# Hybrid diffusion backbone, fp32: order of the launch, of the convolution's first spectra and of modulation blocks changed

### Which function is being tuned?

```python
def ada_params(cond, w, b):
    m = jax.nn.silu(cond) @ w + b
    return jnp.split(m[..., None, :], N_MOD, axis=-1)

def modulate(x, g, shift, scale):
    return rms_norm(x, g) * (1 + scale) + shift

def fft_conv_bidir(u, kern):
    L = u.shape[1]
    n = 2 * L
    u_f = jnp.fft.rfft(u.astype(jnp.float32), n=n, axis=1)
    k_f = jnp.fft.rfft(kern, n=n, axis=0)
    return jnp.fft.irfft(u_f * k_f[None], n=n, axis=1)[:, :L]

def hyena_mix(p, short_w, w1, b1, freq, w2, b2, w3, skip):
    L = p.shape[1]
    p = short_conv(p, short_w)
    x0, x1, v = jnp.split(p, 3, axis=-1)
    u = v * x1
    kern = hyena_kernel(L, w1, b1, freq, w2, b2, w3)
    y = fft_conv_bidir(u, kern).astype(u.dtype) + u * skip
    return x0 * y
...
    def run(s, mod):
        sh1, sc1, g1, sh2, sc2, g2 = mod
        p = modulate(s, norm1, sh1, sc1) @ w_in
        y_h = hyena_mix(p[..., :3 * HY_WIDTH], hy_short, hy_w1, hy_b1, hy_freq, hy_w2, hy_b2, hy_w3, hy_skip)
        y_f = fourier_mix(p[..., 3 * HY_WIDTH:])
        s = s + g1 * (jnp.concatenate([y_h, y_f], axis=-1) @ w_out)
        return s + g2 * swiglu(modulate(s, norm2, sh2, sc2), ffn_wg, ffn_wu, ffn_wd)
```

### What was edited?

It changes the order in which work is issued, the order of loads in `SEQ` and the waits that go with them; no arithmetic is added or removed.

- Launch: xt is loaded after three modulation blocks instead of one. TensorE takes modulation block 1 ahead of the first filter taps and block 2 between the two sets of taps. Its filter products 3 and 4 move behind the columns of the first unit. ScalarE copies them and takes absolute values of the second half of the taps after the first norm's scaling; VectorE waits for fewer copies.
- Convolution: VectorE takes transposed tile 2 after the first product and makes the low part of the first spectrum's real part before tiles 3 to 5. ScalarE makes the first spectrum's high part after four transposed tiles, and the six skip scalings after all of them. `backward(0)` waits for five transposed tiles instead of six. One modulation block moves from behind `backward(5)` to ahead of the last transposes, the others one place forward. VectorE's split of the third output block moves behind the last result.
- Feed-forward: two `oda` blocks are loaded and multiplied ahead of the last down product; two more stand ahead of the norm's mean, one between mean and `norm_wide`, and three instead of five behind.

```diff
--- before.py
+++ after.py
@@ -63,8 +63,9 @@
         seq += [("win", b), ("ada", UNIT + b)]
     seq += [("ada", i) for i in range(UNIT + WIN, ADA)]
     seq += [("wout", b) for b in range(WOUT)]
-    seq += FFN[0:2] + [("oda", i) for i in range(UNIT)] + FFN[2:]
-    seq += [("oin", 0), ("oin", 1)] + [("oda", i) for i in range(UNIT, 2 * UNIT)]
+    seq += FFN[0:2] + [("oda", i) for i in range(UNIT)] + FFN[2:-1]
+    seq += [("oda", UNIT), ("oda", UNIT + 1)] + FFN[-1:]
+    seq += [("oin", 0), ("oin", 1)] + [("oda", i) for i in range(UNIT + 2, 2 * UNIT)]
     seq += [("oin", b) for b in range(2, OWIN)] + [("oout", 0), ("oout", 1)]
     seq += [("oda", i) for i in range(2 * UNIT, 3 * UNIT)] + [("oout", 2), ("oout", 3)]
     return seq
@@ -502,7 +503,7 @@
                 sp.dma_start(raw[:, slot, 0:n], src).then_inc(raw_loaded[slot], 16)
 
             for n, name in enumerate(SEQ):
-                if n == 1:
+                if n == 3:
                     sp.dma_start(xin[:], a["xt"].rearrange("(k p) t -> p k t", p=P)).then_inc(c_x, 16)
                 load(*block_at(n), source(a, name))
             for i in range(NEXP * ROUND_BLOCKS):
@@ -641,11 +642,11 @@
             even_modulation(0)
             pe.wait_ge(f_sin, 1)
             mm(ps[1][0:64, 0:L], w12[0:64, 64:128], sred[:], start=True, stop=True).then_inc(f_ps, 1)
+            even_modulation(1)
             pe.wait_ge(c_tap, 32)
             filter_taps(0)
-            even_modulation(1)
+            even_modulation(2)
             filter_taps(1)
-            even_modulation(2)
             even_modulation(3)
             pe.wait_ge(c_filt, 32)
             filter_spectrum(0, (0, 1))
@@ -656,12 +657,11 @@
             filter_spectrum(0, (2,))
             even_modulation(5)
             norm_wide(0, T, 3)
-            filter_spectrum(0, (3, 4))
             even_modulation(6)
-            pe.wait_ge(setup, 2)
             filter_l1(0)
             even_modulation(7)
             even_columns(0)
+            filter_spectrum(0, (3, 4))
 
             def transpose_u(c):
                 if c == 0:
@@ -717,9 +717,10 @@
             def backward(i):
                 if i == 0:
                     pe.wait_ge(tab_lo, 2)
-                    pe.wait_ge(ut_lo, HT)
+                if i < 2:
+                    pe.wait_ge(ut_lo, HT - 1 + i)
                 else:
-                    pe.wait_ge(m_z, i - 1) if i >= 2 else None
+                    pe.wait_ge(m_z, i - 1)
                 pe.wait_ge(x_im_lo, i + 1)
                 pe.wait_ge(x_re_lo, i + 1)
                 for s in range(2):
@@ -756,6 +757,7 @@
             transpose_u(2)
             transpose_u(3)
             forward(1)
+            even_modulation(UNIT + WIN)
             transpose_u(4)
             transpose_u(5)
             for i in range(HT):
@@ -765,7 +767,8 @@
                     fourier_channels(0)
                     fourier_channels(1)
                 backward(i)
-                even_modulation(UNIT + WIN + i)
+                if i < HT - 1:
+                    even_modulation(UNIT + WIN + i + 1)
             fourier_tokens(0)
             fourier_tokens(1)
             even_columns(2)
@@ -834,14 +837,16 @@
                 ffn_in("gate", pair, 0, ff_silu)
                 ffn_down(pair - 1)
                 ffn_in("up", pair, 2, ff_a)
-            ffn_down(FF_PAIRS - 1)
             pe.wait_ge(oa_read, 1)
             for i in (0, 1):
                 modulation("oda", UNIT + i, 7)
+            ffn_down(FF_PAIRS - 1)
+            for i in (2, 3):
+                modulation("oda", UNIT + i, 7)
             norm_mean(2, ssum, sq[:, (KT - 1) % 2], T, 4, 0)
-            modulation("oda", UNIT + 2, 7)
+            modulation("oda", UNIT + 4, 7)
             norm_wide(2, T, 5)
-            for i in range(3, UNIT):
+            for i in range(5, UNIT):
                 modulation("oda", UNIT + i, 7)
 
 
@@ -1281,11 +1286,13 @@
             filter_copy(1)
             act.wait_ge(setup, 2)
             norm_root(0, T, 7, 104)
-            for n in range(2, 5):
-                filter_copy(n)
+            filter_copy(2)
             through("win", 0)
             even_rows(0)
-            norm_scale(0, sq0, 0, emod, 0, also=lambda d: filter_abs(1) if d == KT - 1 else None)
+            norm_scale(0, sq0, 0, emod, 0)
+            filter_copy(3)
+            filter_copy(4)
+            filter_abs(1)
 
 
             for n, tile in enumerate(WIN_TILES):
@@ -1310,24 +1317,32 @@
                 if n == 2 * WIN - 4:
                     even_rows(1)
 
-            for c in range(HT):
+            def transposed_hi(c):
                 act.wait_ge(ut_ps, c + 1)
                 copy(hhi[:, c], ps[4 + c % 2][:]).then_inc(ut_hi, 1)
-                nc.scalar.activation(u[:, c], u[:, c], ACT.Identity, scale=col("skip", c)).then_inc(skips, 1)
-
-            def result_hi_part(i):
-                act.wait_ge(m_z, i + 1)
-                copy(hhi[:, i], x0c[:, i]).then_inc(m_hi, 1)
-
-            for i in range(HT):
-                if i:
-                    act.wait_ge(m_ps, i)
+
+            def spectrum_hi(i):
                 act.wait_ge(x_im_sum, i + 1)
                 copy(hhi[:, HT + 1], tmp[:, 2]).then_inc(x_im_hi, 1)
                 act.wait_ge(x_re_sum, i + 1)
                 copy(hhi[:, HT], tmp[:, 0]).then_inc(x_re_hi, 1)
-                if i:
-                    result_hi_part(i - 1)
+
+            for c in range(4):
+                transposed_hi(c)
+            spectrum_hi(0)
+            for c in range(4, HT):
+                transposed_hi(c)
+            for c in range(HT):
+                nc.scalar.activation(u[:, c], u[:, c], ACT.Identity, scale=col("skip", c)).then_inc(skips, 1)
+
+            def result_hi_part(i):
+                act.wait_ge(m_z, i + 1)
+                copy(hhi[:, i], x0c[:, i]).then_inc(m_hi, 1)
+
+            for i in range(1, HT):
+                act.wait_ge(m_ps, i)
+                spectrum_hi(i)
+                result_hi_part(i - 1)
                 if 2 <= i < 5:
                     through("wout", i - 2)
             act.wait_ge(x_re_lo, HT)
@@ -1644,6 +1659,8 @@
                 def lo(d):
 
                     dve.wait_ge(n_hi, 8 * n + d + 1)
+                    if n == 0 and d == 4:
+                        dve.wait_ge(f_k, 5)
                     for s, at in enumerate(halves):
                         m = vv.scalar_tensor_tensor(out=hlo[:, d, at], in0=sqb[:, d % 2, at],
                                                     scalar=mod[:, shift + d, s:s + 1],
@@ -1668,7 +1685,7 @@
             dve.wait_ge(emod_made, 1)
             gains(emod, 0, "e_norm1", 0)
             dve.wait_ge(f_l1, 1)
-            dve.wait_ge(f_kcopy, 5)
+            dve.wait_ge(f_k, 3)
             norm_dve(0, xin, sq0, 3, emod, 0)
 
 
@@ -1732,22 +1749,23 @@
                 dve.wait_ge(m_hi, i + 1)
                 vv.tensor_tensor(hlo[:, i], x0c[:, i], hhi[:, i].bitcast(F32), ALU.subtract).then_inc(m_ready, 1)
 
-            for c in range(3):
-                transposed_lo(c)
+            transposed_lo(0)
+            transposed_lo(1)
             products(0)
+            transposed_lo(2)
+            real_lo(0)
             for c in range(3, HT):
                 transposed_lo(c)
-            for i in range(HT):
-                if i:
-                    products(i)
-                    result(i - 1)
+            for i in range(1, HT):
+                products(i)
+                result(i - 1)
                 real_lo(i)
-                if i:
-                    result_lo(i - 1)
-                if 3 <= i:
+                result_lo(i - 1)
+                if 3 <= i < 5:
                     through("wout", i - 3)
             result(HT - 1)
             result_lo(HT - 1)
+            through("wout", 2)
             for q in range(2):
                 dve.wait_ge(m_hi, HT + q + 1)
                 vv.tensor_tensor(hlo[:, HT + q], ps[4 + q][:], hhi[:, HT + q].bitcast(F32),
```

More of the change, by code:

```diff
@@ L1311, in _ @@
                     even_rows(1)
-            for c in range(HT):
+            def transposed_hi(c):
                 act.wait_ge(ut_ps, c + 1)
                 copy(hhi[:, c], ps[4 + c % 2][:]).then_inc(ut_hi, 1)
+            def spectrum_hi(i):
+                act.wait_ge(x_im_sum, i + 1)
+                copy(hhi[:, HT + 1], tmp[:, 2]).then_inc(x_im_hi, 1)
+                act.wait_ge(x_re_sum, i + 1)
+                copy(hhi[:, HT], tmp[:, 0]).then_inc(x_re_hi, 1)
+            for c in range(4):
[4 more added lines that the diff above has]
+            for c in range(HT):
                 nc.scalar.activation(u[:, c], u[:, c], ACT.Identity, scale=col("skip", c)).then_inc(skips, 1)
```

### What does the profiler show before the change?

How to read it: one execution, slowest core, us unless ns; L and a number is a source line. 1 busy time by engine, 2 the same in 40 slices (tenths; PEclk the granted TensorE clock), 3 DMA queues, 4 the chain that set the end, 5 groups by cost and what they waited for, 6 DMA issues and landing times.

```text
span 1840.9 us, 21440 instructions
## 1 busy us (share of the span) xinstructions
PE 1789.8 (97%) x8804; PEld 1440.7 (78%) x8804; DVE 1326.4 (72%) x1301; ACT 995.3 (54%) x904; POOL 60.0 (3%) x59
## 2 busy tenths in 40 slices
PE   6999899999999999998999999999999999999998
PEld 2677777888888868687778888888888888888886
DVE  3544745454554556748889888898898898898987
ACT  2421423221222234556677677776776777777765
POOL 2100212000000020000000000000000000000000
PEclk9999999999999999998999999999999999999999
DMA  9444246222222345265989999999999999999994
GB/s 365 197 176 182 100 175 253 90 115 92 96 87 91 115 179 206 94 250 219 349 330 361 359 352 361 354 357 361 350 368 355 348 364 350 361 360 366 359 356 174
DMA packets 68453, 477.60 MB, mean 259 GB/s; under 512 B 7515, under 2 KB 8892, under 8 KB 11388
## 3 DMA queue, kind: packets, MB, share of 16 engines
q1 hardware_dynamic: 66176, 469.79, 68.2%
q0 software_dynamic: 1248, 4.13, 0.6%
q10 hardware_dynamic: 924, 2.22, 0.4%
HBM read 475.07 MB, written 1.05 MB: 259 GB/s over the span
## 4 chain that ended last, share of the span: by engine, by line
PE 92%; DVE 4%; ACT 1%; issue 1%; DMA 1%; POOL 0%; ACTq 0%; DVEq 0%; POOLq 0%
PE ps L552 11%; PE ps L554 11%; PE ps L1085 11%; PE ps L553 11%; PE ps L1087 11%; PE ps L1086 11%; PE ps L1113 6%; PE ps L1115 5%; PE ps L1114 5%; PE ps L570 2%; DVE wlo L1571 2%; PE ps L1103 1%; PE ps L1053 1%; PE ps L609 1%; ACT whi L1193 1%
## 5 line engine op out<-in xcount | busy, mean ns | idle before, releaser
L1571 DVE TENSOR_TENSOR wlo<-raw,whi 128x2048 fp32r<-128x2048 f32 x397 | 902.8, 2288 | 142.8 <-ACT whi L1193 140.4
L1193 ACT ACTIVATE whi<-raw 128x2048 fp32r<-128x2048 f32 x397 | 757.2, 1917 | 208.0 <-PE ps L1087 92.8
L1085 PE MATMUL ps<-whi,hhi 128*128 128x512 f32 x896 | 355.7, 397 | 2.1 <-DVE hlo L2036 1.8
L1087 PE MATMUL ps<-whi,hlo 128*128 128x512 f32 x896 | 350.6, 391 | 0.0
L1086 PE MATMUL ps<-wlo,hhi 128*128 128x512 f32 x896 | 349.2, 390 | 0.0
L552 PE MATMUL ps<-hhi,whi 128*128 128x512 f32 (+1 forms) x784 | 289.2, 369 | 3.3 <-DVE hlo L1648 3.3
L553 PE MATMUL ps<-hlo,whi 128*128 128x512 f32 (+1 forms) x784 | 285.7, 364 | 0.0
L554 PE MATMUL ps<-hhi,wlo 128*128 128x512 f32 (+1 forms) x784 | 285.6, 364 | 0.0
L1087 PEld LDWEIGHTS ps<-whi,hlo 128*128 128x128 f32 x896 | 168.1, 188 | 37.0
L1085 PEld LDWEIGHTS ps<-whi,hhi 128*128 128x128 f32 x896 | 168.3, 188 | 36.4 <-DVE wlo L1571 2.3
L1086 PEld LDWEIGHTS ps<-wlo,hhi 128*128 128x128 f32 x896 | 168.6, 188 | 32.7
(11 more groups left out here) (284 smaller groups left out, 1610.5 us busy)
## 6 DMA issues: line engine op xcount, KB each, us to landing
raw<-w_moe SPq DMA_DIRECT2D x337, 1024.0 KB, 7.2
raw<-w_ffn SPq DMA_DIRECT2D x33, 1024.0 KB, 4.8
raw<-w_ada SPq DMA_DIRECT2D x24, 1024.0 KB, 7.0
raw<-w_oda SPq DMA_DIRECT2D x24, 1024.0 KB, 4.9
raw<-w_in SPq DMA_DIRECT2D x10, 1024.0 KB, 8.7
raw<-w_oin SPq DMA_DIRECT2D x9, 1024.0 KB, 7.8
raw<-w_out SPq DMA_DIRECT2D x4, 1024.0 KB, 4.8
raw<-w_oout SPq DMA_DIRECT2D x4, 1024.0 KB, 7.9
```

What stands on the lines that cost most here:

```text
L1085: mm(ps[bank][:], gathered(hhi, k, s), w[0], start=(k == 0), stop=False)
L1087: m = mm(ps[bank][:], gathered(hlo, k, s), w[0], start=False, stop=(k == KT - 1))
L1193: return nc.scalar.activation(dst, src, ACT.Copy, scale=scale)
L1571: vv.tensor_tensor(wlo[:, at % SPLIT], raw[:, slot], whi[:, at % SPLIT].bitcast(F32), ALU.subtract).then_inc(raw_free[slot], 1)
```

### What were the times without the change?

| | |
|---|---|
| time, median of 3 runs | 1842.49 us (1842.01 to 1842.54) |
| time of the profiled execution | 1842.67 us |
| its span | 1840.9 us |
| TensorE busy | 1789.8 us (97%) |
| VectorE busy | 1326.4 us (72%) |
| ScalarE busy | 995.3 us (54%) |
| GpSimd busy | 60.0 us (3%) |
| DMA | 477.60 MB, mean 259 GB/s |
| DMA, first 60 us | 22.16 MB, mean 369 GB/s |
| landing of xt, as seen by ScalarE's first use | 20.22 us |
| start of the first norm's mean on TensorE | 38.69 us |

### Faster or slower?

The edit saved 0.58% of the run time.

The changed kernel took 1831.76 us (median of 4, 1829.93 to 1832.91) against 1842.49: a ratio of 0.9942, 95% interval 0.9928 to 0.9955, 10.7 us less. The profiled execution took 1831.98 us, its span 1830.2; TensorE was busy for 1788.4 us of it, 1.4 less than before, so 9.3 of the 10.7 us by which the span is shorter are idle time of TensorE.

A forecast was written before the change was run, and what follows sets the result against it. TensorE was taken as almost always setting the time, busy 1,789.8 of 1,840.9 us. Terms 2.7 + 0.8 + 3.5 + 1.3 + 1.0 + 2.0 + 0.8 = 12.1 us gave 1830.5 us, between 1826 and 1836.

The forecast's parts named there:

- the 3.5 us forecast: Launch: 2.7 us from moving two filter products plus 0.8 us from one more modulation block in the early idle stretch.
- Launch: two filter products moved into the wait behind the columns, 2.7 us forecast: Launch: two filter products (2.75 us) leave the path ahead of the last even modulation block for idle 3.35 us behind it.
- Launch: a modulation block into the early wait, 0.8 us forecast: Launch: one more modulation block enters the idle 3.03 us at 17.71 if its data landed; 0.8 of possible 1.9 us.
- Later xt costs nothing: Launch: GpSimd's sums end at 30.83; 5.5 us more is still ahead of their use at 38.69.
- Convolution: first backward product 3.5 us earlier: Convolution: VectorE makes the first spectrum's low part earlier, so the product starts at about 197.5 instead of 201.00.
- Convolution: 1.3 us of a possible 2.6 from the clock: First backward product, at half the clock behind a 3.80 us wait: up to 2.6 us return if clock stays; 1.3 counted.
- Convolution: the block behind the last backward product goes, 1.0 us: Convolution: the modulation block behind the last backward product goes, giving 1.0 us.
- Feed-forward part: two blocks into the wait, 2.0 us, and 0.8 us of clock: Last feed-forward product: two blocks fill most of idle 2.81 us (2.0); slow matmuls behind may be fast, 0.8 of 1.7.
- Little lost later: After the three places: little of the 12.1 us is lost, as the expert part waits for TensorE, not its loads.

### Why was the prediction right, and where its terms were off?

The cause of the outcome: TensorE sets the time, and the change takes about 12 us of waits and half-clock work off it in three stages: about 4 at the launch, 6 in the convolution, 2 around the last feed-forward product. 1.3 us of this are lost again where the experts start. In the profile TensorE idles 9.3 us less and is busy 1.4 us less. With the edits of one stage alone the kernel was faster by 3.5, 5.0 and 1.3 us (ratios 0.9981, 0.9973 and 0.9993), 9.8 together against 10.7 measured at once; the last of the three can't be told from no change by its times, only by its trace. 1831.76 us was measured where 1830.5 was forecast, in a range from 1826 to 1836.

Below, "ahead" is by how much an instruction starts earlier in the changed kernel than the same one in the kernel before. The kernel was 12.1 us ahead up to the experts, the very sum of the terms (12.1), but in part by luck. The launch brought the 3.5 us forecast only because the launch of the kernel before was 0.6 to 1.0 us slower than three others of the same code, and another 0.4 us came from a first load that landed sooner; these stand in for a term of 0.8 at the launch that brought nothing and one of 0.8 at the feed-forward product of which nothing was left.

**Launch: two filter products moved into the wait behind the columns, 2.7 us forecast.** Right in mechanism. With this alone the launch, from its first product to the first projection product, took 41.45 us instead of 45.13. Three kernels with an unchanged launch took 44.15 to 44.53, so the part is worth 2.7 to 3.1 us beyond what two launches of the same code differ by; the rest lies in when the clock rose. The rows show that in the launch's first two filter products: 3.44 us in the trace before, 2.85 in each of those three. The prediction said nothing of the clock behind this wait, 3.35 us before and 0.67 after. It did rise, from 0.50 to 1.00 of the full clock over the first 4.8 us of the projection, and brought nothing: from the first projection product to the next modulation block it took 20.26 us in each of the four traces with the wait filled and 20.06 to 20.40 in the four others, since VectorE hands over a scaled tile only every 1.70 us there.

**Launch: a modulation block into the early wait, 0.8 us forecast.** This step failed. The block did fill the wait (3.03 to 1.17 us), yet the launch was no shorter: 41.65, 41.93 and 42.08 us in the three traces with it, 41.45 in the one that moved only the filter products. The launch's first two filter products started 1.2 us earlier with the block in the wait, 23.2 instead of 24.4 us after the launch's first product, and not 1.9: in its old place part of the block ran at the full clock (two blocks took 3.12 us there, the one that is left 1.93). Then they ran at half the clock and took 4.24 us instead of 2.85, 1.4 more. The prediction looked at whether the data lands in time, and not at the clock that the work behind the wait would get. In the three traces with the block the clock rose 26.0 to 26.9 us after the launch's first product, in four of the five without it after 23.8 to 24.9 (26.1 in the kernel before). Why it rose later is not explained, and the comparison rests on few launches.

**Later xt costs nothing.** Right: with xt, the first norm's input, loaded two transfers later, GpSimd's sums ended at 34.1 us, 3.3 ahead of the mean at 37.4 that needs them.

**Convolution: first backward product 3.5 us earlier.** Right: 3.4. With the modulation blocks left in their places it began as early (11.8 us after the first transpose, 15.2 before), so it is the new order on VectorE and ScalarE that does it.

**Convolution: 1.3 us of a possible 2.6 from the clock.** Right in sum, but by another way than half a chance. The product took 2.9 us instead of 5.3, a gain of 2.4, at a granted clock of 1.00 instead of 0.51; then 1.1 us went back, most of it (0.75) up to the second backward product, since VectorE, which makes each spectrum, now came late for it (0.57 us of waiting there). That the clock comes with the new order, whose wait right ahead of the product is gone, was tested: with the launch's edits alone the wait was 3.83 us and the granted clock 0.50, with the convolution's alone there was no such wait and the clock was 1.00. In all four traces with the old order the product took 4.6 to 5.5 us, in all four with the new one 3.0 to 3.1, counted to the end of its last matmul. These rows look like this, each stretch being that of the first backward product, granted clock the last but two:

```profile
201.00:206.30 5.30, 5.30 (x24) 5.16 (x24) 3.16 (x5) 0.00 (x0) 1.28 (x1) 0.51 0.01 3
```

```profile
193.60:196.50 2.90, 2.90 (x25) 2.77 (x26) 2.28 (x4) 2.90 (x5) 0.32 (x1) 1.00 0.76 316
```

The first is the kernel before, the second the changed one. The Trainium skill says in "TensorE: Matmul & The Clock Gate", section "What's actually happening", that the clock is 2.4 GHz after sustained work and 1.2 GHz after idling, and nothing between; the trace agrees, with 0.23 and 0.43 us from one 512-column product to the next.

**Convolution: the block behind the last backward product goes, 1.0 us.** Right: 1.2 in the whole change, and 1.1 between the kernels with and without the moved blocks (5.9 against 4.8 us).

**Feed-forward part: two blocks into the wait, 2.0 us, and 0.8 us of clock.** The first is right: the wait shrank by 1.84 us. The down product ran 1.35 us faster too, but 1.1 us of that turned into waiting for GpSimd's sums (0.88 to 1.97 us). Of the 0.8 forecast nothing reached the end of the stage, 2.0 us in all: there a chain binds, GpSimd's last sum, mean, root, spread, VectorE's scaling. One more block put ahead of the mean, taken from behind it, cut TensorE's wait for the mean by 0.9 us and left the first input product nearly where it was, 12.04 against 12.30 us after the down product, now behind a wait of 0.71 us for VectorE.

**Little lost later.** Half right. Up to the experts nothing was lost. There 1.3 us went in two steps, through the clock in work that both kernels share. First, the products that gather the experts' tokens start at half the clock in both; it rose 4.8 us after the first of them instead of 3.4, and the 32 products took 6.2 instead of 5.6 us. Second, behind a wait of 1.84 us that both kernels have, the changed one ran its first expert products at half the clock, another 0.7 us. The gather's stretch and TensorE's rows behind the wait, first before, then after:

```profile
834.30:839.90 5.60, 5.56 (x32) 5.35 (x32) 4.04 (x9) 2.52 (x7) 0.00 (x0) 0.70 0.02 4
841.70 0.49 PE L1085 MATMUL ps<-whi,hhi 128*128 128x512 f32 x1 [1.84 <-DVE hlo L2036]
841.70:845.00 3.30, 3.03 (x12) 2.17 (x12) 2.74 (x5) 3.30 (x4) 0.00 (x0) 1.00 0.00 0
```

```profile
822.20:828.40 6.20, 6.19 (x32) 5.98 (x32) 4.04 (x9) 2.52 (x6) 0.00 (x0) 0.61 0.02 4
830.23 0.68 PE L1090 MATMUL ps<-whi,hhi 128*128 128x512 f32 x1 [1.84 <-DVE hlo L2054]
830.20:833.60 3.40, 3.37 (x8) 2.72 (x9) 2.84 (x5) 3.40 (x4) 0.00 (x0) 0.53 0.00 0
```

This loss is in both traces of kernels with all three parts (1.3 and 1.5 us) and in none of the six others. In the two, the clock rose 4.8 and 5.2 us after the gather's first product and fell again behind the wait; in the six it rose after 3.3 to 4.1 us and stayed. Why it rises later in some kernels than in others, before the same waits, stays open. The same section of the Trainium skill says that the number of slow products at a kernel's start differs between runs of one kernel; no kernel was traced twice here, but between kernels with the same code in a stage such differences came to 0.6 to 1.0 us at the launch and, in four kernels, to 1.5 to 1.6 us from the mean of the norm ahead of layer 1 to the columns behind it.

### What carries over to other kernels?

Count an idle stretch of the binding engine twice: by its length, and by the clock that the work behind it gets; then look whether the engine that feeds the next step can follow, for here it took back 1.1 of 2.4 us in the convolution and all of it in the first projection. Work put into a wait can be worth nothing where what follows runs at half the clock anyway (the launch's early wait) or stands on another engine's chain; work taken from ahead of the instruction that opens such a chain, and put into the wait behind it, was worth its full length here (2.7 to 3.1 us for 2.75). For terms of one or two microseconds judge by the starts of the same instruction in both traces, stage by stage: the total moved by as much in stages that no edit touched.

### What did the hardware show that was not expected?

- Kernels with the same instructions and waits in a stage differed there by 1.3 to 1.8 us, through stretches at half the clock that came, stayed away or were twice as long: 3.1 to 4.7 us ahead over one unchanged norm and 4.7 to 3.2 over the next, in one run. Within its 25 executions the kernel before took between 1840.5 and 1844.3 us.
- The same wait of 1.84 us left the granted clock at 1.00 in one kernel and was followed by 0.53 over 3.4 us in the other. In the first the clock had been full for 2.2 us of work ahead of the wait, in the second for 1.4.
- Filling 1.9 us of an early wait left the launch as long as it was; the two filter products behind it took 4.24 instead of 2.85 us.
- Twice the clock for the first projection products, behind a filled wait, left their stage as long as it was, 20.26 us against 20.06 to 20.40.
